# A hybrid diffusion trunk on eight cores: the gate product of the state-space scan moved from VectorE, in place, to GpSimd, into two tiles

## The chip, the cores and the metric

One Trainium2 chip, eight NeuronCores, all running the same program on different data. The time is device microseconds of the slowest core, from one launch to its end. Of each kernel several runs are timed and one more execution is recorded by the profiler.

## What is computed

Two trunk layers, each with a mixer of three parallel head groups and a gated MLP with a short convolution. The change touches one of the three groups, the bidirectional state-space scan (6 heads, state 128, head width 64). Cut to what matters:

```
# both directions, chunks of tokens; q = C, k = B, v = x * dt, log_a = dt * A
decay    = exp(cumsum differences inside the chunk, masked)
scores   = (q k^T) * decay
o_intra  = scores @ v
o_inter  = (q @ S_prev) * exp(cum)          # S_prev: state before the chunk
y        = o_intra + o_inter (forward) + the same (backward) + D * x
y_ssd    = rmsnorm(y * silu(z), ssd_norm_g)
```

The product `y * silu(z)` of the last line, 384 values for each token, is the step that the change moves. The rmsnorm behind it takes the mean square of this product over the 384 values.

## The kernel before

Each core holds six segments of 256 tokens, worked off in two groups, (layer, 0) with four segments and (layer, 1) with two. There are two layers, so four passes in all: (0, 0), (0, 1), (1, 0), (1, 1). Each pass goes through retention, the projections and convolutions of the middle, the state-space scan, the output projection, the second norm and the MLP. A scan works on chunks of 128 tokens: eight chunks (`nch = 8`) in group 0, four in group 1, so 24 chunks in the kernel.

Every engine has its own program, with its instructions in an order written out by hand. Engines meet only at semaphores (`tick` counts one up when an instruction has finished, `at` names the value to wait for), and an instruction that waits holds everything behind it on its engine.

For chunk c of a scan:

- GpSimd (`pool_ssdscan`, L1877) first makes `Vs` for the state pass. Then, for each chunk, it makes the table X(c) (L1897, one instruction for each direction, 768 values a partition) once TensorE has read the one before (`pe_sE` of c - 1, there is one X tile), and then the table V(c) (L1902, two instructions, 384 values each, into one of two tiles). In pass (0, 0) it also issues some weight loads (L504) behind V.
- TensorE (`pe_ssdscan`, L868) turns X(c) into decay exponents (`decay`, L893, f32, eight matmuls, called E below), makes the scores (L898), the read of the state (L919) and, once VectorE's `As(c)` and GpSimd's V(c) are there, the chunk's output (L931, L932). Behind that stands the transpose of chunk c - 1 (`turn`, L904). In group 1 a unit of 22 to 24 matmuls of the other group's down projection (L629) is put in at chunks 0 and 3.
- ScalarE (`act_ssdscan`, L1307) makes `Wd = exp(...)` from E (`weights`, L1327). When the gate product of chunk c is ready, it makes the mean square, its root and the scaled copy `unb` (L1345 to L1353). After the transpose it writes the result to `ycT` (`out`, L1332).
- VectorE (`dve_ssdscan`, L1674) makes, in this order: the scaled state part into the tile `ti` (L1720), the add of the chunk's output (L1725), the add of the two directions (L1727), the gate product in place (L1729), then for chunk c + 1 the masked scores `Sm` (L1704, two) and their product with `Wd`, `As` (L1711, two). There is one tile `ti`, so L1720 of chunk c waits until ScalarE has made `unb` of chunk c - 1.

The output projection (L998) starts when `ycT` of the last chunk is written. The loads of some of its weights (`load_next`, L487) wait for the same point.

Of the kernel before, what the change touches and what calls it, by code (L numbers as in the profile page):

```python
# [135 lines left out]
def emit(known):  # L136
# [22 lines left out]
    with ExitStack() as st:  # L159
# [47 lines left out]
        def layout0():  # L207
# [86 lines left out]
            Z.A = [AR.alloc(f"As{i}", [128, 2, 6, 128], BF16) for i in range(2)]  # L294
            Z.un = [AR.alloc(f"unb{i}", [128, 384], BF16) for i in range(2)]
            assert AR.top <= gates
            AR.release(own)
            Z.t = [AR.alloc(f"ti{i}", [128, 2, 384], F32) for i in range(1)]
            Z.ss = AR.alloc("ss", [128, 2], F32)
            Z.jk = AR.alloc("junk", [128, 384], BF16)  # L300
            B.lru, B.ssd = U, Z
            AR.release(top)
# [15 lines left out]
        def layout1(low):  # L318
# [70 lines left out]
            AR.release(vs)  # L389
            Z.t = [AR.alloc(f"ti{i}", [128, 2, 384], F32) for i in range(1)]  # L390
            assert AR.top <= conv
            AR.release(conv)
# [13 lines left out]
            AR.release(top)  # L406
            Z.Sbf = AR.alloc("Sbfs", [128, nch, 2, 384], BF16)

            AR.release(top)
# [77 lines left out]
        def load_next(q, e, count):  # L487

            for _ in range(count):
                i = load_free.n  # L490
                pl, _, pname = order[i]
                s = slot_of[i]
                if before[i] >= 0:
                    j = place[used[before[i]]]
                    q.wait_ge(*at(USER[order[j][2][0]], "piece", j))
                if opens[i]:
                    ol, og = opens[i]
                    last = (7, 3)[og]
                    q.wait_ge(*at("act_syc", ol, og, last))
                    q.wait_ge(*at("dve_st", ol, og, last, "u"))  # L500
                    q.wait_ge(*at("act_un", ol, og, last))
                    q.wait_ge(*at("out_lru", ol, og))
                off, nk, ncols = POFF[pname]
                e.dma_start(out=wbuf[s][:, 0:nk * ncols], in_=wpk_d[pl][:, off:off + nk * ncols]).then_inc(*tick(f"w{s}", i, by=16))  # L504
                load_free.n += 1
# [801 lines left out]
        def act_ssdscan(q, e, l, g, Z, nch, seg0):  # L1307
# [28 lines left out]
            for c in range(nch):  # L1336
                if c + 1 < nch:
                    weights(c + 1)
                if c > 0:
                    out(c - 1)  # L1340
                u = Z.t[0][:, 0, :]
                q.wait_ge(*at("dve_st", *K, c, "u"))
                if c > 0:
# [330 lines left out]
        def dve_ssdscan(q, e, l, g, Z, seg0, nseg):  # L1674
# [40 lines left out]
            for c in range(nch):  # L1715
                t = Z.t[0]
                q.wait_ge(*at("pe_sI", *K, c))
                if c > 0:
                    q.wait_ge(*at("act_un", *K, c - 1))
                e.tensor_tensor(out=six(t[:]), in0=pair(pd[3])[:, :, 0:384].rearrange("p d (a b) -> p d a b", a=6), in1=bc(Z.sm[:, 0, :, c, :].unsqueeze(3), [128, 2, 6, 64]), op=ALU.mult).then_inc(*tick("dve_st", *K, c, 0))  # L1720
# [6 lines left out]
                e.tensor_tensor(out=t[:, 0, :], in0=t[:, 0, :], in1=t[:, 1, :], op=ALU.add).then_inc(*tick("dve_st", *K, c, 2))  # L1727
                q.wait_ge(*at("dve_st", *K, c, 2))
                e.tensor_tensor(out=t[:, 0, :], in0=t[:, 0, :], in1=Z.SZ[:, c, :], op=ALU.mult).then_inc(*tick("dve_st", *K, c, "u"))  # L1729
                if c + 1 < nch:  # L1730
# [146 lines left out]
        def pool_ssdscan(q, e, l, g, Z, nch):  # L1877
# [13 lines left out]
            if g == 1:  # L1891
                load_free(q, e, rank[l, 0, ("dn", 5)])
            for c in range(nch):
                if c > 0:
# [3 lines left out]
                ins.then_inc(*tick("pool_X", *K, c))  # L1898
                if c >= 2:
                    q.wait_ge(*at("pe_so", *K, c - 2))  # L1900
                for d in range(2):
                    ins = e.tensor_tensor(out=six(Z.V[c % 2][:, d, :]), in0=six(Z.XS[:, c, :]), in1=bc(Z.dt[:, d, c, :].unsqueeze(2), [128, 6, 64]), op=ALU.mult)  # L1902
                ins.then_inc(*tick("pool_V", *K, c))
                if K == (0, 0) and 3 <= c < 6:
                    load_free(q, e, rank[1, 0, ("ada", c - 3)])

        def pool_small(q, e):
# [232 lines left out]
```

## Time and profile before

| | |
|---|---|
| median of 3 timed runs | 1857.47 us (1857.47 to 1875.55) |
| the profiled execution | 1861.87 us |
| its span, slowest core (core 1) | 1860.3 us |
| spans of the eight cores | 1835.8 to 1860.3 us |
| busy shares | TensorE 77%, VectorE 67%, ScalarE 49%, GpSimd 20% |

The span runs from the first to the last instruction of a core; what lies around it is 1861.87 - 1860.3 = 1.6 us. The four scans take 74.0, 48.6, 73.5 and 48.6 us of the span, from the first X to the last write of `ycT`. A busy share is a mean over stages that have different limits, so the profile is read stage by stage. In the traces PE is TensorE, DVE is VectorE, ACT is ScalarE and POOL is GpSimd.

### The profile page before, as it was taken

The numbers are of one execution on the slowest core, as the hardware profiler recorded it, in microseconds if no ns is written. First come the engines' busy times: TensorE is split into PE (matmuls) and PEld (weight loads), VectorE is DVE, ScalarE is ACT, GpSimd is POOL, SyncE is SP. The second block draws the span as 40 slices with busy tenths as digits, with TensorE's granted clock in tenths as the row PEclk, the third lists the DMA queues.
The fourth block names the chain that finished last, engine by engine and source line by source line (L and its number), as shares of the span: only waits on it lengthen the run. The fifth ranks groups of instructions, "written<-read, shape, count | busy, mean of one in ns | idle before, by whom it ended". The sixth has DMA issues, their size and how long they took to land.

```text
span 1860.3 us, 29933 instructions; the slowest of 8 cores (1835.8 to 1860.3 us)
## 1 busy us (share of the span) xinstructions
PE 1431.0 (77%) x10338; PEld 945.2 (51%) x10338; DVE 1237.7 (67%) x1902; ACT 904.4 (49%) x1518; POOL 377.6 (20%) x410
## 2 busy tenths in 40 slices
PE   0666844776998988689895784467699898867987
PEld 0334532435886544348653453243588754533863
DVE  1676477837998346749865747874799934674874
ACT  1533663436555446345643367433655554633562
POOL 1442005710000200510034200571000020061000
PEclk9978976988999989799997897688899999978999
DMA  9967311363423331289736630105442334127965
GB/s 184 171 105 125 70 23 43 58 101 70 92 55 68 64 69 20 50 138 175 126 68 102 122 72 7 43 1 90 81 92 36 61 71 75 34 50 112 163 116 164
DMA packets 49956, 156.52 MB, mean 84 GB/s; under 512 B 13840, under 2 KB 21904, under 8 KB 40592
## 3 DMA queue, kind: packets, MB, share of 16 engines
q0 software_dynamic: 27072, 130.65, 41.0%
q1 hardware_dynamic: 22736, 23.96, 4.1%
q8 instruction: 86, 1.41, 0.3%
q14 instruction: 62, 0.51, 0.1%
HBM read 271.83 MB, written 13.39 MB: 153 GB/s over the span
## 4 chain that ended last, share of the span: by engine, by line
PE 35%; DVE 25%; issue 17%; DMA 8%; ACT 7%; POOL 5%; SPq 1%; DVEq 1%; POOLq 0%; ACTq 0%
PE psd L629 10%; DVE uacc L1835 10%; DMA wbuf<-wpk 6%; DVE actT L1825 5%; PE psd L998 4%; PE psd L893 4%; PE psd L666 2%; PE psd L833 2%; POOL X L1897 2%; PE psd L702 2%; PE psd L1023 2%; PE psd L769 2%; DMA xT<-xT 2%; DVE cacc L1587 2%; PE psd L778 1%
## 5 line engine op out<-in xcount | busy, mean ns | idle before, releaser
L1023 PE MATMUL psd<-h2T,wbuf 128*128 128x258 bf16 x4224 | 480.2, 275 | 33.6 <-DVE h2T L1556 28.9
L1023 PEld LDWEIGHTS psd<-h2T,wbuf 128*128 128x128 bf16 x4224 | 409.4, 98 | 105.0 <-issue 43.3
L504 POOL DMA_DIRECT2D wbuf<-wpk x168 | 90.0, 538 | 1156.7 <-PE psd L1023 495.5
L629 PE MATMUL psd<-actT,wbuf 128*128 128x512 bf16 x1056 | 243.1, 389 | 24.0 <-DVE uacc L1837 20.7
L1396 ACT ACTIVATE uacc<-psd,pk 128x512 f32<-128x512 f32 x264 | 195.8, 770 | 45.3 <-PE psd L1023 44.5
L1837 DVE SCALAR_TENSOR_TENSOR uacc<-psd,pk,uacc 128x512 f32<-128x512 f32 x264 | 198.2, 751 | 28.5 <-DVE uacc L1835 1.4
L1835 DVE SCALAR_TENSOR_TENSOR uacc<-psd,pk,uacc 128x512 f32<-128x512 f32 x264 | 196.6, 745 | 26.4 <-ACT uacc L1396 26.4
L1778 DVE SCALAR_TENSOR_TENSOR xT<-psd,modT,xT 128x512 f32<-128x512 f32 x96 | 71.8, 748 | 198.5 <-PE psd L629 115.4
L629 PEld LDWEIGHTS psd<-actT,wbuf 128*128 128x128 bf16 x1056 | 105.1, 100 | 152.8 <-issue 38.5
L1384 ACT ACTIVATE uacc<-uacc 128x512 f32<-128x512 f32 x132 | 83.4, 632 | 191.7 <-DVE uacc L1837 191.6
L893 PE MATMUL psd<-X,cmat 128*128 128x384 f32 x192 | 95.2, 656 | 39.9 <-POOL X L1897 39.9
L666 PE MATMUL psd<-wbuf,hT 128*128 128x384 bf16 x576 | 106.8, 336 | 18.2 <-ACT hT L1100 10.7
L1587 DVE SCALAR_TENSOR_TENSOR cacc<-psd,pk,cacc 128x512 f32<-128x512 f32 x126 | 92.7, 748 | 15.6 <-ACT cacc L1222 6.5
L998 PE MATMUL psd<-ycT,wbuf 128*128 128x512 bf16 x384 | 97.9, 408 | 5.7 <-ACT ycT L1332 5.7
L833 PE MATMUL psd<-hT,wbuf 128*128 128x259 bf16 x672 | 96.3, 307 | 2.8 <-ACT gi L1211 2.7
L1825 DVE TENSOR_TENSOR actT<-uacc,uacc 128x512 bf16<-128x512 f32 x132 | 90.1, 683 | 1.2 <-ACT uacc L1384 1.2
L893 PEld LDWEIGHTS psd<-X,cmat 128*128 128x128 f32 x192 | 47.2, 258 | 74.8 <-issue 65.5
L1897 POOL TENSOR_TENSOR X<-cmat,laT 128x768 f32<-128x768 f32 x48 | 77.2, 1627 | 37.7 <-PE psd L893 37.6
L666 PEld LDWEIGHTS psd<-wbuf,hT 128*128 128x128 bf16 x576 | 55.5, 101 | 52.7 <-issue 23.6
L833 PEld LDWEIGHTS psd<-hT,wbuf 128*128 128x128 bf16 x672 | 71.5, 109 | 19.6 <-issue 3.4
L1887 POOL TENSOR_TENSOR Vss<-XStok,dte 128x384 bf16<-128x384 bf16 x48 | 43.1, 922 | 134.4 <-DVE dte L1641 127.3
L998 PEld LDWEIGHTS psd<-ycT,wbuf 128*128 128x128 bf16 x384 | 39.5, 104 | 57.9 <-issue 18.7
(218 smaller groups left out, 2111.4 us busy)
## 6 DMA issues: line engine op xcount, KB each, us to landing
wbuf<-wpk POOLq DMA_DIRECT2D x72, 1024.0 KB, 14.7
wbuf<-wpk POOLq DMA_DIRECT2D x32, 704.0 KB, 8.0
wbuf<-wpk POOLq DMA_DIRECT2D x24, 768.0 KB, 8.2
wbuf<-wpk POOLq DMA_DIRECT2D x32, 256.0 KB, 6.1
xT<-xT SPq DMA_DIRECT2D x24, 256.0 KB, 22.2
yT<-yo SPq DMA_DIRECT2D x24, 256.0 KB, 2.1
o_ssd<-Sst SPq DMA_DIRECT2D x24, 192.0 KB, 2.0
wbuf<-wpk POOLq DMA_DIRECT2D x8, 512.0 KB, 7.7
```

The source lines that it names most:

```text
L629: ins = e.matmul(out=ps[bank][:, :], lhsT=wv[:, kc, :], rhs=bufs[g].actT[:, kc, tb * 512:(tb + 1) * 512], start=(kc == 0), stop=(kc == 21))
L666: ins = e.matmul(out=ps[i % 5][:, 0:384], lhsT=chunk(hT, kc, c), rhs=wv[:, kc, :], start=(kc == 0), stop=(kc == 7))
L833: ins = e.matmul(out=pair(pd[x % 3])[:, s2, 0:259], lhsT=wv[:, kc, (fc % 4) * 128:(fc % 4 + 1) * 128], rhs=hT[:, kc, 2 * p + s2, 0:259], s ...
L893: ins = e.matmul(out=ps[2 * own + half][:, 0:384], lhsT=STRICT[d], rhs=Z.X[:, d, 3 * half:3 * half + 3, :].rearrange("p a b -> p (a b)"), ...
L998: ins = e.matmul(out=ps[1 + i % 5][:, :], lhsT=wv[:, kc, :], rhs=B.ycT[:, kc, tb * 512:(tb + 1) * 512], start=(kc == 0), stop=(kc == 7))
L1023: ins = e.matmul(out=pair(pd[u % 4])[:, s2, 0:258], lhsT=wv[:, kc, j * 128:(j + 1) * 128], rhs=B.h2T[:, kc, 2 * p + s2, :], start=(kc == 0 ...
L1396: e.activation(out=ua[:], in_=pair(pd[u % 4])[:, :, 1:257], func=AF.Identity, scale=pk[:, l, wc:wc + 1], bias=pk[:, l, wb:wb + 1]).then_in ...
L1587: ins = e.scalar_tensor_tensor(out=ca[:], in0=x3[:, :, tap:tap + 256], scalar=pk[:, l, wc + tap:wc + tap + 1], in1=ca[:], op0=ALU.mult, op ...
L1825: e.tensor_tensor(out=B.actT[:, i // ntb, (i % ntb) * 512:(i % ntb + 1) * 512].rearrange("p (a b) -> p a b", a=2), in0=B.uacc[(2 * i + 1) ...
L1835: e.scalar_tensor_tensor(out=ua[:], in0=u3[:, :, 0:256], scalar=pk[:, l, wc:wc + 1], in1=ua[:], op0=ALU.mult, op1=ALU.add).then_inc(*tick( ...
L1837: e.scalar_tensor_tensor(out=ua[:], in0=u3[:, :, 2:258], scalar=pk[:, l, wc + 2:wc + 3], in1=ua[:], op0=ALU.mult, op1=ALU.add).then_inc(*t ...
L1897: ins = e.tensor_tensor(out=Z.X[:, d, :, :], in0=bc(TRI[d].unsqueeze(1), [128, 6, 128]), in1=bc(Z.la[:, d, c, :].unsqueeze(2), [128, 6, 12 ...
```

## The change

GpSimd makes the gate product, from `ti` and the gate `SZtok`, into one of two new tiles `u0` and `u1` (384 f32 values a partition each, placed where nothing else lives during the scan). VectorE no longer makes it. On GpSimd's program the product of chunk c - 2 stands between X(c) and V(c), and those of the last two chunks stand behind the last V. It waits for VectorE's add of that chunk and, because there are two tiles, for ScalarE's reading of the chunk two before. ScalarE reads `u` in place of `ti`. VectorE's L1720 waits for GpSimd's product of the chunk before it, where it waited for ScalarE.

```
@@ pool_ssdscan
+            def gate(c):
+                q.wait_ge(*at("dve_st", *K, c, 2))
+                if c >= 2:
+                    q.wait_ge(*at("act_un", *K, c - 2))
+                e.tensor_tensor(out=Z.u[c % 2][:], in0=Z.t[0][:, 0, :], in1=Z.SZ[:, c, :], op=ALU.mult).then_inc(*tick("pool_u", *K, c))
+
             for c in range(nch):
                 ...
                 ins.then_inc(*tick("pool_X", *K, c))
                 if c >= 2:
+                    gate(c - 2)
+                if c >= 2:
                     q.wait_ge(*at("pe_so", *K, c - 2))
                 ...
                 ins.then_inc(*tick("pool_V", *K, c))
                 ...
+            gate(nch - 2)
+            gate(nch - 1)
@@ dve_ssdscan
                 if c > 0:
-                    q.wait_ge(*at("act_un", *K, c - 1))
+                    q.wait_ge(*at("pool_u", *K, c - 1))
                 ...
-                q.wait_ge(*at("dve_st", *K, c, 2))
-                e.tensor_tensor(out=t[:, 0, :], in0=t[:, 0, :], in1=Z.SZ[:, c, :], op=ALU.mult).then_inc(*tick("dve_st", *K, c, "u"))
@@ act_ssdscan
-                u = Z.t[0][:, 0, :]
-                q.wait_ge(*at("dve_st", *K, c, "u"))
+                u = Z.u[c % 2][:]
+                q.wait_ge(*at("pool_u", *K, c))
@@ load_next
-                    q.wait_ge(*at("dve_st", ol, og, last, "u"))
+                    q.wait_ge(*at("pool_u", ol, og, last))
```

## Rows read from the trace of the kernel before

**Rows 1.** Busy time by engine over the span, from the page.
```profile
PE 1431.0 (77%) x10338; PEld 945.2 (51%) x10338; DVE 1237.7 (67%) x1902; ACT 904.4 (49%) x1518; POOL 377.6 (20%) x410
```

**Rows 2.** Chain that ended last, pass (0, 0), in order of time: start, us, what.
```profile
350.07 0.57 DVE ti L1725
350.73 1.37 DVE ti L1727
...
353.12 0.75 DVE Sm L1704 x2
354.03 1.84 DVE As L1711 x2
...
378.34 0.57 DVE ti L1729
379.05 0.63 ACT junk L1345 x2
```

**Rows 3.** Timeline of GpSimd, pass (0, 0), TensorE at full clock: start, us, what.
```profile
341.84 2.89 POOL L1897 TENSOR_TENSOR X<-cmat,laT 128x768 f32<-128x768 f32 x2 [1.57 <-PE psd L893]
...
347.97 3.70 POOL L1897 TENSOR_TENSOR X<-cmat,laT 128x768 f32<-128x768 f32 x2 [0.49 <-PE psd L893]
351.64 2.24 POOL L1902 TENSOR_TENSOR V<-XStok,dtT 128x384 bf16<-128x384 bf16 x2
...
354.91 3.71 POOL L1897 TENSOR_TENSOR X<-cmat,laT 128x768 f32<-128x768 f32 x2 [0.49 <-PE psd L893]
```

**Rows 4.** Timeline of VectorE over the same stretch and the scan's end.
```profile
347.09 1.83 DVE L1711 TENSOR_TENSOR As<-Sm,Wd 128x768 bf16<-128x768 f32 x2 [0.17 <-DVE Sm L1704]
...
350.73 1.36 DVE L1727 TENSOR_TENSOR ti<-ti 128x384 f32<-128x384 f32 x1
352.19 1.00 DVE L1729 TENSOR_TENSOR ti<-ti,SZtok 128x384 f32<-128x384 f32 x1
353.12 0.74 DVE L1704 TENSOR_TENSOR Sm<-psd,cmat 128x256 f32<-128x256 f32 x2
...
377.68 0.56 DVE L1727 TENSOR_TENSOR ti<-ti 128x384 f32<-128x384 f32 x1
378.34 0.56 DVE L1729 TENSOR_TENSOR ti<-ti,SZtok 128x384 f32<-128x384 f32 x1
```

**Rows 5.** Groups of GpSimd instructions by line: count, busy us, mean ns.
```profile
L1861 POOL TENSOR_TENSOR Vs<-Vtok,rend 128x384 bf16<-128x384 bf16 x48 | 38.5, 833 | 28.3 <-PE psd L689 14.6 <-ACT Vtok L1154 13.6
L1871 POOL TENSOR_TENSOR Qs<-QT,rdec 128x768 bf16<-128x768 bf16 x16 | 26.8, 1702 | 24.8 <-PE psd L751 24.7
```

**Rows 6.** L1871 by itself: ns min/median/max; its operands are two full tiles.
```profile
L1871 POOL TENSOR_TENSOR Qs<-QT,rdec x16: 1634/1647/2094, 125.9 to 1054.7; 128x768 bf16<-128x768 bf16 x16
```

**Rows 7.** Timelines of GpSimd, VectorE and TensorE, pass (0, 0), TensorE at half clock.
```profile
334.10 2.90 POOL L1897 TENSOR_TENSOR X<-cmat,laT 128x768 f32<-128x768 f32 x2 [2.71 <-PE psd L893]
336.95 2.24 POOL L1902 TENSOR_TENSOR V<-XStok,dtT 128x384 bf16<-128x384 bf16 x2
339.15 1.12 POOL L504 DMA_DIRECT2D wbuf<-wpk  x2
...
336.37 1.05 DVE L1727 TENSOR_TENSOR ti<-ti 128x384 f32<-128x384 f32 x1
...
337.25 4.43 PE L893 MATMUL psd<-X,cmat 128*128 128x384 f32 x8 [1.39 <-POOL X L1897]
...
351.93 2.82 PE L893 MATMUL psd<-X,cmat 128*128 128x384 f32 x8 [1.02 <-POOL X L1897]
```

**Rows 8.** Timeline of GpSimd, pass (1, 0).
```profile
1221.83 2.89 POOL L1897 TENSOR_TENSOR X<-cmat,laT 128x768 f32<-128x768 f32 x2 [2.71 <-PE psd L893]
...
1227.95 3.71 POOL L1897 TENSOR_TENSOR X<-cmat,laT 128x768 f32<-128x768 f32 x2 [1.02 <-PE psd L893]
```

**Rows 9.** Timelines of GpSimd, VectorE and TensorE, pass (0, 1).
```profile
766.74 2.90 POOL L1897 TENSOR_TENSOR X<-cmat,laT 128x768 f32<-128x768 f32 x2 [2.85 <-PE psd L893]
772.80 2.00 POOL L1902 TENSOR_TENSOR V<-XStok,dtT 128x384 bf16<-128x384 bf16 x2 [3.17 <-PE psd L932]
775.46 3.61 POOL L1897 TENSOR_TENSOR X<-cmat,laT 128x768 f32<-128x768 f32 x2 [0.66 <-PE psd L893]
...
773.56 0.56 DVE L1727 TENSOR_TENSOR ti<-ti 128x384 f32<-128x384 f32 x1
...
780.83 4.49 PE L893 MATMUL psd<-X,cmat 128*128 128x384 f32 x8
```

**Rows 10.** VectorE hands to GpSimd, pass (0, 0): the producer and its reader.
```profile
290.42 0.25 DVE L1641 TENSOR_TENSOR dte<-dtT,smT 128x96 f32<-128x96 f32 x1
...
290.82 2.40 POOL L1887 TENSOR_TENSOR Vss<-XStok,dte 128x384 bf16<-128x384 bf16 x3 [27.76 <-DVE dte L1641]
```

More of the change, by code:

```diff
@@ L295, in layout0 @@
             Z.un = [AR.alloc(f"unb{i}", [128, 384], BF16) for i in range(2)]
+            Z.u = [AR.alloc("u0", [128, 384], F32)]
             assert AR.top <= gates
@@ L300, in layout0 @@
             Z.jk = AR.alloc("junk", [128, 384], BF16)
+            Z.u.append(AR.alloc("u1", [128, 384], F32))
+            assert AR.top <= own + 6144
             B.lru, B.ssd = U, Z
@@ L390, in layout1 @@
             Z.t = [AR.alloc(f"ti{i}", [128, 2, 384], F32) for i in range(1)]
+            Z.u = [AR.alloc("u0", [128, 384], F32)]
             assert AR.top <= conv
@@ L407, in layout1 @@
             Z.Sbf = AR.alloc("Sbfs", [128, nch, 2, 384], BF16)
+            Z.u.append(AR.alloc("u1", [128, 384], F32))
+            assert AR.top <= yc
             AR.release(top)
```

## The prediction

> **What bounds the kernel now.** Over the whole span TensorE is busy 77%, VectorE 67% and GpSimd 20% [rows 1]. These means say little here, because the change lives in the four scans only. They take 74.0 + 48.6 + 73.5 + 48.6 = 244.7 us, 13% of the span. So I read the chain of waits inside a scan next, and then the timelines of GpSimd and VectorE side by side.
>
> The chain through the second half of pass (0, 0) runs on VectorE: the add with the state part, the add of the two directions, the masks, `As`, over and over [rows 2]. TensorE is at full clock there: E takes 2.82 us, where it took 4.43 us at half clock [rows 7]. One chunk takes from X at 347.97 to X at 354.91, 6.94 us [rows 3].
>
> What the reader should see is that the durations in this stretch are stretched. The add of the two directions takes 1.36 us here and 0.56 us at the scan's end, where GpSimd is idle; the product takes 1.00 and 0.56 us [rows 4]. The 1.36 us end at 352.09, which is 0.42 us after the X pair ends at 351.67 [rows 3, 4]. X itself takes 3.70 us for a pair that starts while `As` is running (347.09 to 348.92), and 2.89 us where it does not [rows 3, 4]. So a VectorE instruction with both operands in SBUF and a GpSimd instruction do not run together: the later one waits for the earlier one to end. The Trainium skill, SBUF — State Buffer, section "Who interferes with whom", says that the two engines share one read path and that whichever starts first keeps it for its whole instruction. The trace agrees: 0.42 us after the other's end, each time.
>
> From this comes the account that I use, the time in which this shared path is held in one chunk. X pair: 351.67 - 348.86 (the end of `As`) = 2.81 us. From 351.67 to the end of V at 353.88 are 2.21 us, of which the add and the product hold 0.42 each, so the V pair holds 1.37. `As` pair: 1.83 less 0.14 (what 0.56 is above 0.42) = 1.69. Sum 2.81 + 0.42 + 0.42 + 1.37 + 1.69 = 6.71 of the 6.94 us [rows 3, 4]. In this stretch the path that both engines share is full to within 0.23 us, whoever makes the product.
>
> **Part one: the product leaves VectorE.** It is 24 instructions. On VectorE each one is worth 0.93 us where it is stretched (352.19 to 353.12) and 0.66 us where it is not. On the shared path it gives back 0.42 us [rows 4].
>
> **Part two: the product comes to GpSimd.** No row of the trace shows it. The low end is `Vs`, 384 values against a broadcast operand, 0.83 us [rows 5]. The high end is X or `Qs` for 768 values, 1.65 us, since the product's operands are two full tiles and one is f32 [rows 6]. I take the low side. `Qs` also has two full tiles and takes 1.65 us where an X instruction, with its broadcasts, takes half of 2.90, 1.45. That is 13% more, so 0.83 x 1.13 = 0.93 us, of which about 0.80 hold the path. The Trainium skill, GPSIMD Engine Reference, section "Elementwise — side-by-side cycle accounting", gives 4497 ns for an add of 2048 f32 values; by its slope 384 values would be an estimated 0.84 us, and the sum below would be 0.1 us a chunk less.
>
> **Part three: stretches at full clock.** The path is held 6.71 - 0.42 + 0.80 = 7.09 us a chunk. That is already above 6.94, and with the 0.23 us that were not used before it is 7.32. So such a chunk gets 0.15 to 0.38 us longer; I take 0.28. I count five: three in pass (0, 0) and two in pass (1, 0), where the intervals are 6.9 to 7.0 us. Five by 0.28 is +1.4 us. The shorter VectorE chain is worth nothing there, since the next late thing is the path.
>
> **Part four: stretches at half clock.** An interval is 7.8 us, and X pair, E and the handovers set it: X at 334.10, E at 337.25, X again at 341.84 [rows 3, 7]. The product of chunk 1 can start when both X (337.00) and the add (337.42) are done, at about 337.6. It ends at 338.5. The V pair behind it ends by 340.2, or by 341.0 if half of `As` comes in between. Two load issues (1.12 us) stand behind V in this one interval, and with them GpSimd is free between 341.3 and 342.1, where X could start at 341.84. So the cover is 0.5 us at best and lacks 0.3 us at worst. Without the loads it is over a microsecond, and these chunks cost nothing.
>
> **Part five: group 1.** Here the moved product stops GpSimd's queue. In pass (0, 1) X ends at 769.64, but the add of chunk 0 ends at 774.12, because a unit of the down projection stands ahead of it. V(2) ran at 772.80; it now stands behind the product (774.3 to 775.2) and ends near 776.8. X(3), which began at 775.46, moves by 1.4 us. Its reader is E at 780.83, while X ended at 779.07 and a handover takes 0.26 us, so the slack is 1.5 us [rows 9]. It is just hidden. If TensorE comes to that point sooner, it is not. I take 0.
>
> **Part six: the ends of the scans.** The last product has no cover. Before, from the end of the add (378.24) to ScalarE (379.05) were 0.81 us [rows 2, 4]. Now it is a handover to GpSimd, 0.15 us [rows 10], the product, 0.93, and a handover to ScalarE, which no row shows; I take 0.2, bounded by 0.05 and 0.4. That is 1.28, so +0.47 us, four times: +1.9. Against it, VectorE runs with GpSimd idle in the interval ahead of the last chunk and saves 0.66 us there. It counts twice in group 0 (-1.3). In group 1 a unit of the down projection stands between, and I take half, -0.7.
>
> **Part seven: waits.** L1720 now waits for GpSimd's product in place of ScalarE's copy. In the steady stretch the product ends over 2 us ahead of it. The loads behind the scan wait for the last `ycT` anyway. Both cost nothing.
>
> **Sum.** +1.4 + 1.9 - 1.3 - 0.7 = +1.3 us on the profiled execution's 1861.87 us, so 1863.2. The median stands 4.4 us below the profiled execution, so I predict 1857.47 + 1.3 = 1858.8, rounded to 1859 us. This is within 1%, and 1% (18.6 us) is about what a measurement of this kernel can tell from no change.
>
> **The rivals.**
>
> *The shorter VectorE chain shows (faster).* If `As` slips in between two GpSimd instructions, X is no longer held up by it, and the interval at full clock falls to the loop of X and E. Rows show such intervals: 1221.83 to 1227.95, 6.12 us [rows 8]. This gives 6.94 - 6.12 = 0.82 us in five chunks, -4.1, with -0.1 from the ends (1.9 - 1.3 - 0.7) in all -4.2: 1853 us. For it speaks that VectorE is the chain's engine [rows 2]. Against it speaks the account of the path, 6.71 of 6.94. If the path did not matter at all, the bound is 24 x 0.93 = 22 us, and nothing in the rows supports that. Chance 0.20.
>
> *GpSimd's queue becomes the bound (slower).* The product waits for VectorE's add, and V and the next X wait behind it. In a full-clock chunk after the X pair: 0.42 for the add, 0.2, 0.93, a V pair of 1.61 with both `As` in between (1.69), then X 2.81. That is 7.66, +0.7 a chunk over five, +3.6. In group 1 the 1.4 us come out, twice, +2.8. The ends stay at -0.1, and the loads in pass (0, 0) add 0.3. In all +6.6: 1864 us. It decides from the point at which V(c) ends after TensorE has finished E(c). Chance 0.20.
>
> *The product on GpSimd costs like X (slower).* At 1.65 us it adds 0.7 us more in each of the 24 chunks where nothing covers it, up to 17 us: 1876 us at the most, and with the cover at half clock about 1868. Chance 0.05.
>
> *TensorE's clock falls otherwise.* An E at half clock is 1.6 us longer than one at full clock [rows 7], and the granted clock changes several times in each scan. A shift of the stretches by a few microseconds may turn two to four of them either way, 3 to 6 us. It adds to every case and has a chance of its own of 0.07, as the cause that decides.
>
> *The change does nothing.* If the product were not on the path before or after, 1857. Chance 0.03.
>
> **How the numbers follow.** The forecast has 0.45, with its own range of 1856 to 1862. The range is 1850 to 1867: it reaches down past 1853 and up past 1864 with the clock's few microseconds, and leaves out the X-like price. Faster by over 1% needs 18.6 us, which is nearly the bound of 22: 0.02. Slower by over 1% needs the X-like price nowhere covered: 0.04. Within 1%: 0.94.
>
> **What would show it.** The product on GpSimd should take 0.83 to 0.95 us alone. The intervals between X pairs at full clock should be 7.1 to 7.3 us, not 6.1. Between the last add and ScalarE's square there should be 1.2 to 1.3 us. VectorE's add in the steady stretch should still be stretched, and `As` more often than before. In group 1, V(2) should begin near 2.4 us later while E(3) stays. I am wrong if the intervals settle near 6.2 us, or if X starts late behind V at half clock too.

## The result: slower, 1.0099 [1.0074, 1.0125], and the profile after

The changed kernel takes 1885.41 us in the median, beside 1862.65 us for the kernel before on the same chip. The ratio is 1.0099, with a 95% interval of [1.0074, 1.0125]. That is some 18 us, where +1.3 us were forecast, and it lies outside the range. A part of the executions of either kernel was disturbed and is left out of the ratio, which is why the two medians are 23 us apart.

The page of the kernel after, busy time by engine, on its slowest core, which is core 4:

```profile
PE 1448.7 (77%) x10286; PEld 955.8 (51%) x10338; DVE 1231.9 (65%) x1878; ACT 903.4 (48%) x1518; POOL 408.2 (22%) x434
```

The shares of busy time stay nearly where they were [rows 1]. GpSimd has 24 instructions and 31 us more, VectorE 24 fewer and only 6 us less. Of the chain that ended last, VectorE had 25% and GpSimd 5% on core 1 before, and 24% and 7% on the same core after: over the whole span little moved. The next thing to read is the length of a scan, on one core. The windows of core 1 over passes (0, 0) and (0, 1); the columns are length, the busy times of the five engines, granted clock, DMA share and GB/s. The kernel before:

```profile
301.20:375.20 74.00, 46.87 (x404) 29.82 (x404) 58.40 (x73) 30.98 (x74) 52.39 (x43) 0.80 0.26 58
746.60:795.20 48.60, 33.69 (x189) 18.63 (x189) 36.10 (x41) 15.35 (x36) 24.89 (x20) 0.79 0.20 45
```

The kernel after:

```profile
301.20:381.30 80.10, 50.95 (x416) 32.30 (x414) 56.74 (x65) 31.24 (x79) 56.69 (x45) 0.73 0.21 44
746.80:797.20 50.40, 33.36 (x188) 18.14 (x185) 30.32 (x34) 16.15 (x40) 26.79 (x21) 0.77 0.12 29
```

Pass (0, 0) is 6.1 us longer on this core, and TensorE's granted clock in it fell from 0.80 to 0.73. The mean over all eight cores is less a matter of chance. By it the four scans went from 245.3 to 258.0 us: +4.3, +1.7, +4.1 and +2.5, in all +12.7.

Inside a chunk, GpSimd's timeline shows what happens (core 1, pass (0, 0), after; it answers to [rows 3]; columns are start, us, what, and in brackets the idle time before with what ended it):

```profile
343.41 2.89 POOL L1908 TENSOR_TENSOR X<-cmat,laT 128x768 f32<-128x768 f32 x2 [0.55 <-PE psd L899]
346.93 0.91 POOL L1902 TENSOR_TENSOR u<-ti,SZtok 128x384 f32<-128x384 f32 x1 [0.62 <-DVE ti L1733]
347.80 3.04 POOL L1915 TENSOR_TENSOR V<-XStok,dtT 128x384 bf16<-128x384 bf16 x2
350.79 0.59 POOL L510 DMA_DIRECT2D wbuf<-wpk  x1
351.41 2.90 POOL L1908 TENSOR_TENSOR X<-cmat,laT 128x768 f32<-128x768 f32 x2
354.94 0.91 POOL L1902 TENSOR_TENSOR u<-ti,SZtok 128x384 f32<-128x384 f32 x1 [0.63 <-DVE ti L1733]
```

VectorE over the same stretch (answers to [rows 4]):

```profile
345.67 1.06 DVE L1733 TENSOR_TENSOR ti<-ti 128x384 f32<-128x384 f32 x1
346.65 0.74 DVE L1710 TENSOR_TENSOR Sm<-psd,cmat 128x256 f32<-128x256 f32 x2
347.56 2.60 DVE L1717 TENSOR_TENSOR As<-Sm,Wd 128x768 bf16<-128x768 f32 x2 [0.17 <-DVE Sm L1710]
```

TensorE's E over the same stretch (answers to the last line of [rows 7]):

```profile
346.56 2.82 PE L899 MATMUL psd<-X,cmat 128*128 128x384 f32 x8 [1.40 <-POOL X L1908]
...
354.56 5.46 PE L899 MATMUL psd<-X,cmat 128*128 128x384 f32 x8 [2.42 <-POOL X L1908]
```

The reader should see four things. The X pair ends at 346.30, and VectorE's add, which had stood ready since 345.67, ends 0.43 us later, at 346.73: it was held until X was through. GpSimd in turn stands for 0.62 us for this add. Behind the product, the V pair takes 3.04 us where it took 2.24 [rows 3], since both `As` run against it (2.60 where it was 1.83 [rows 4]). And X begins at 351.41, though E had read the last table at 349.38: 2.0 us late, where before X began 0.15 us after E. The interval between two X pairs is 0.63 + 0.87 + 2.99 + 0.62 on top of X's 2.89, which makes 8.00 us. It was 6.94 [rows 3]. The next E waits 2.42 us for its table and then runs at half clock, 5.46 us.

The chain of waits through the same chunk (core 1, after; it answers to [rows 2]) has changed engines:

```profile
345.67 1.07 DVE ti L1733
...
346.94 0.13 POOL u L1902
...
347.80 1.63 POOL V L1915 x2
...
350.79 0.59 POOL wbuf L510
...
351.41 2.91 POOL X L1908 x2
...
354.56 5.47 PE psd L899 x8
```

Before, this chain ran along VectorE; now, after the add, it is GpSimd's queue in its order, and then E. By line, on core 1, the kernel before:

```profile
L1902 POOL TENSOR_TENSOR V<-XStok,dtT 128x384 bf16<-128x384 bf16 x48 | 56.3, 1191 | 10.2 <-PE psd L932 10.2
L1711 DVE TENSOR_TENSOR As<-Sm,Wd 128x768 bf16<-128x768 f32 x48 | 52.8, 1141 | 8.3 <-ACT Wd L1327 4.8 <-DVE Sm L1704 3.5
```

And after (busy us, mean ns of one, idle time before with its releaser):

```profile
L1915 POOL TENSOR_TENSOR V<-XStok,dtT 128x384 bf16<-128x384 bf16 x48 | 67.3, 1421 | 0.0
L1902 POOL TENSOR_TENSOR u<-ti,SZtok 128x384 f32<-128x384 f32 x24 | 24.7, 1031 | 52.8 <-DVE ti L1733 52.8
L1717 DVE TENSOR_TENSOR As<-Sm,Wd 128x768 bf16<-128x768 f32 x48 | 62.4, 1339 | 8.3 <-ACT Wd L1333 4.8 <-DVE Sm L1710 3.5
```

The product itself takes 24.7 us of GpSimd, and its wait for VectorE 52.8 us, of which the waits behind the last V cost the queue nothing. V and `As`, whose own work did not change, take 11.0 and 9.6 us more. The X pairs, which no longer start against `As`, take 5.0 us less (77.2 and 72.2 us on this core).

Is it so in every chunk? For this I took all intervals between two X pairs on the eight cores and parted them by the clock of the E in between (an E of over 3.6 us is "slow"). "X behind E" is the mean time from E's end to the next X:

| | intervals before | us | X behind E | intervals after | us | X behind E |
|---|---|---|---|---|---|---|
| group 0, fast E | 47 | 6.48 | 0.16 | 37 | 7.56 | 1.57 |
| group 0, slow E | 65 | 8.49 | 0.15 | 75 | 8.40 | 0.16 |
| group 1, fast E | 16 | 8.62 | 0.15 | 16 | 11.27 | 2.82 |
| group 1, slow E | 32 | 8.24 | 0.15 | 32 | 8.29 | 0.15 |

Where E is slow, GpSimd's queue is done ahead of it and X follows as before. Where E is fast, the queue is later than E. In group 0 that is, for each core, 37 x 1.08 / 8 = 5.0 us for the intervals that stayed fast and 10 x (8.40 - 6.48) / 8 = 2.4 us for the ten that turned slow, less 65 x 0.09 / 8 = 0.7: 6.7 of the 8.4 us by which the scans of group 0 grew. The rest, 1.8 us, lies behind the last X, whose E was fast in all 16 cases before and is slow in all 16 after. The scans of group 1 grew by the other 4.2 us: their one interval with a fast E gave 2.65 us each, and their ends gave a part back.

### The profile page after: what moved, and what is told of

It is laid out like the page before. It is cut to its first block, busy times and chain, and to the rows that moved or that the text cites. A ratio compares the mean times of both kernels' runs of the same rounds, so it can differ in the third digit from the quotient of the medians.

```text
span 1883.9 us, 29897 instructions; the slowest of 8 cores (1847.5 to 1883.9 us)
## 1 busy us (share of the span) xinstructions
PE 1448.7 (77%) x10286; PEld 955.8 (51%) x10338; DVE 1231.9 (65%) x1878; ACT 903.4 (48%) x1518; POOL 408.2 (22%) x434
## 4 chain that ended last, share of the span: by engine, by line
PE 41%; DVE 21%; issue 16%; DMA 7%; POOL 7%; ACT 7%; SPq 1%; DVEq 1%; POOLq 0%; ACTq 0%; another core or an unknown queue 0%
PE psd L635 10%; DVE uacc L1839 8%; PE psd L1029 6%; DMA wbuf<-wpk 5%; PE psd L1004 5%; PE psd L899 4%; DVE actT L1829 4%; POOL X L1908 3%; PE psd L672 2%; PE psd L839 2%; PE psd L708 2%; DMA xT<-xT 2%; PE psd L775 2%; DVE cacc L1593 1%; PE psd L784 1%
## 5 line engine op out<-in xcount | busy, mean ns | idle before, releaser
L1029 PE MATMUL psd<-h2T,wbuf 128*128 128x258 bf16 x4224 | 493.7, 280 | 31.6 <-DVE h2T L1562 28.8
L1029 PEld LDWEIGHTS psd<-h2T,wbuf 128*128 128x128 bf16 x4224 | 416.3, 99 | 109.5 <-issue 42.3
L635 PE MATMUL psd<-actT,wbuf 128*128 128x512 bf16 x1031 | 245.5, 397 | 24.7 <-DVE actT L1829 19.8
L899 PE MATMUL psd<-X,cmat 128*128 128x384 f32 x192 | 100.4, 686 | 51.8 <-POOL X L1908 51.8
L839 PEld LDWEIGHTS psd<-hT,wbuf 128*128 128x128 bf16 x672 | 71.6, 109 | 20.4 <-issue 4.2
L1908 POOL TENSOR_TENSOR X<-cmat,laT 128x768 f32<-128x768 f32 x48 | 72.5, 1531 | 21.5 <-PE psd L899 21.4
```

The source lines that it names most:

```text
L635: ins = e.matmul(out=ps[bank][:, :], lhsT=wv[:, kc, :], rhs=bufs[g].actT[:, kc, tb * 512:(tb + 1) * 512], start=(kc == 0), stop=(kc == 21))
L839: ins = e.matmul(out=pair(pd[x % 3])[:, s2, 0:259], lhsT=wv[:, kc, (fc % 4) * 128:(fc % 4 + 1) * 128], rhs=hT[:, kc, 2 * p + s2, 0:259], s ...
L899: ins = e.matmul(out=ps[2 * own + half][:, 0:384], lhsT=STRICT[d], rhs=Z.X[:, d, 3 * half:3 * half + 3, :].rearrange("p a b -> p (a b)"), ...
L1029: ins = e.matmul(out=pair(pd[u % 4])[:, s2, 0:258], lhsT=wv[:, kc, j * 128:(j + 1) * 128], rhs=B.h2T[:, kc, 2 * p + s2, :], start=(kc == 0 ...
L1908: ins = e.tensor_tensor(out=Z.X[:, d, :, :], in0=bc(TRI[d].unsqueeze(1), [128, 6, 128]), in1=bc(Z.la[:, d, c, :].unsqueeze(2), [128, 6, 12 ...
```

## The experiments

For each kernel the mean over the eight cores of the four scans' length is given beside the time, since the change lives there. Two executions of the same changed kernel gave 258.0 and 258.3 us for it, so a difference of one or two microseconds in the sum can be read, and hardly less. Each row has one trace. Of the 128 E of group 0 on the eight cores, the column "slow E" gives those at half clock in pass (0, 0) and in pass (1, 0), of 64 each.

| kernel | four scans, us | against before | slow E | time, ratio [95%] |
|---|---|---|---|---|
| before | 245.3 | | 34, 31 | |
| changed | 258.0 | +12.7 | 46, 45 | 1.0099 [1.0074, 1.0125] |
| changed, again | 258.3 | +13.0 | 45, 45 | 1.0083 [1.0060, 1.0106] |
| tiles only | 245.3 | -0.1 | 32, 32 | 1.0008 [0.9991, 1.0025] |
| before + read-path load on GpSimd | 255.6 | +10.3 | 47, 45 | 1.0057 [1.0038, 1.0075] |
| before + two memsets on GpSimd | 250.5 | +5.1 | 40, 45 | no ratio |
| changed, product behind V | 248.0 | +2.7 | 36, 41 | 1.0010 [0.9957, 1.0062] |
| changed, half the product | 246.8 | +1.5 | 42, 29 | 0.9974 [0.9938, 1.0009] |
| before + matmuls | 241.3 | -4.1 | 22, 18 | 1.0002 [0.9958, 1.0046] |
| changed + matmuls | 252.1 | +6.7 | 36, 25 | 1.0051 [1.0014, 1.0088] |
| before, V on ScalarE | 244.7 | -0.7 | 37, 34 | 0.9991 [0.9965, 1.0016] |
| the same + matmuls | 242.3 | -3.1 | 20, 24 | 0.9978 [0.9966, 0.9989] |
| changed, V on ScalarE | 236.7 | -8.6 | 32, 39 | 0.9966 [0.9953, 0.9980] |
| the same + matmuls | 231.5 | -13.9 | 24, 20 | 0.9938 [0.9920, 0.9956] |

**The changed kernel again.** No edit.

> The changed kernel once more, for the spread of its scans. In the first trace the four scans grew by 4.3, 1.7, 4.1 and 2.5 us in the mean of the eight cores, 12.7 us in all. Theory Q (GpSimd's queue is the bound: the product waits for VectorE's add, and V and the next X stand behind it) and theory P (the shared path alone) both expect the same growth again to within 2 us, 11 to 15 us, and a time 12 to 20 us above the kernel before. If the growth is a matter of TensorE's clock in one execution (theory C), the scans' sum falls back below 8 us.

The scans' cost repeats (+3.8, +2.5, +4.2, +2.4). What does not repeat is a second difference of the first profile: outside the scans it was 4.6 us longer in the mean, nearly all of it on cores 4 and 5 in the MLP stage behind scan (0, 1). A window of core 4 there, after:

```profile
841.00:921.00 80.00, 80.00 (x607) 65.76 (x605) 66.81 (x94) 40.79 (x58) 4.56 (x9) 0.81 0.71 123
```

And before:

```profile
830.00:910.00 80.00, 74.80 (x643) 62.69 (x642) 73.98 (x110) 45.08 (x69) 6.33 (x12) 0.98 0.88 152
```

The granted clock was 0.81 against 0.98, in a stage that the change does not touch. Run again, the rest of the kernel is 0.1 us shorter than before. So these 4.6 us belong to that one execution, and the 12.7 to the change.

**Tiles only.** VectorE makes the product as before, but into `u0` and `u1`; ScalarE reads them, and L1726 waits for the product in place of ScalarE.

```
@@ dve_ssdscan
-                e.tensor_tensor(out=t[:, 0, :], in0=t[:, 0, :], in1=Z.SZ[:, c, :], op=ALU.mult)...
+                e.tensor_tensor(out=Z.u[c % 2][:], in0=t[:, 0, :], in1=Z.SZ[:, c, :], op=ALU.mult)...
```

> The product stays on VectorE but is written to the two new tiles, and ScalarE reads those. Only the tiles and the looser waits of the change are left. Theories Q and P expect nothing: scans within 1.5 us of the kernel before in their sum, ratio 0.997 to 1.003. If the new tiles or their waits cost something by themselves, the sum grows by over 3 us.

The scans stay at 245.3 us, and the time too. The tiles are worth nothing. The wait of L1726 is here for VectorE's own product; that it costs nothing with GpSimd's product either is read from the trace of the changed kernel, where all 43.2 us of idle time before L1726 on core 1 were ended by TensorE. So part seven held, and all of the cost is in the product's new engine and place.

**A load on GpSimd without a wait.** The kernel before, with one more product on GpSimd between X and V that waits for no one, of `XStok` and the gate. There are 16 of them, as the trace counts them, not the 18 of the expectation.

```
@@ pool_ssdscan
+            def extra(c):
+                e.tensor_tensor(out=Z.u[c % 2][:], in0=Z.XS[:, c, :], in1=Z.SZ[:, c, :], op=ALU.mult)
+                if c >= 2:
+                    extra(c - 2)
```

> The kernel before, with one more product of 384 values on GpSimd between X(c) and V(c), of two tiles that are long there (XStok and SZtok), into a tile that nobody reads; it waits for nothing, and VectorE still makes the real product. GpSimd is as busy as in the change and reads SBUF, but never waits for the add. There are 18 such products and not 24 (none behind the last V). Theory P (the shared path is full, 6.71 of 6.94 us, and gets 0.8 us more) expects full-clock intervals of 7.5 to 7.7 us and the scans' sum 4 to 9 us up. Theory Q (the wait of 0.6 us for the add, and the V pair then meeting both As) expects less than the change, under 4 us, since the wait is gone and E covers the rest.

The scans of group 0 get 7.0 and 3.2 us longer, those of group 1 not at all. Both theories missed. Theory P wanted full-clock intervals of 7.5 to 7.7 us; they are 6.53 us in the mean (34 of them), hardly above the 6.48 of the kernel before. Theory Q wanted less than 4 us in all. GpSimd, core 1, this kernel:

```profile
334.11 2.90 POOL L1906 TENSOR_TENSOR X<-cmat,laT 128x768 f32<-128x768 f32 x2 [1.75 <-PE psd L899]
336.96 1.22 POOL L1900 TENSOR_TENSOR u<-XStok,SZtok 128x384 f32<-128x384 bf16 x1
338.15 1.93 POOL L1913 TENSOR_TENSOR V<-XStok,dtT 128x384 bf16<-128x384 bf16 x2
...
341.15 2.91 POOL L1906 TENSOR_TENSOR X<-cmat,laT 128x768 f32<-128x768 f32 x2
344.01 0.91 POOL L1900 TENSOR_TENSOR u<-XStok,SZtok 128x384 f32<-128x384 bf16 x1
```

VectorE and TensorE beside the last two of these lines:

```profile
339.44 6.30 DVE L1717 TENSOR_TENSOR As<-Sm,Wd 128x768 bf16<-128x768 f32 x2 [0.17 <-DVE Sm L1710]
...
346.10 0.26 PE L937 MATMUL psd<-V,As 128*128 128x64 bf16 x2 [5.58 <-DVE As L1717]
```

Here is where most of the cost in pass (0, 0) comes from. GpSimd makes X and the product without a gap, and one `As` instruction of VectorE stands until both are through: it ends at 345.74, 0.82 us after the product. The pair takes 6.30 us in place of 1.83, TensorE waits 5.58 us for it, and the next E, which stands behind this on TensorE's program, comes late. It is so on seven of the eight cores. This one interval has 12.07 us in the mean of all where it had 8.06, 4.0 of the 7.0 us. In the changed kernel no such thing happens: none of its pairs of `As` takes over 3.1 us. Its product waits for VectorE's add first, which is the likely reason, and was not tested. The prediction took it that whichever of the two engines starts first keeps the path. Here the second `As` began at 340.81 by the trace and X at 341.15, and it was `As` that was held. So this kernel is not the changed kernel without its wait, but one with a loss of its own.

**Two memsets there.** The same place is held by two memsets, which read nothing.

```
+                for i in range(2):
+                    ins = e.memset(ap=Z.u[i][:], constant=0.0)
```

> The same as the kernel with one more product on GpSimd, but in place of the product two memsets of 384 f32 values each, some 0.7 to 0.9 us in all, which read nothing. It takes GpSimd's time but not the shared read path. Theory P expects almost nothing, under 2 us in the scans' sum. If it is the time on GpSimd's queue that counts, the growth is near that of the kernel with the read.

GpSimd, core 1, this kernel:

```profile
346.64 0.76 POOL L1903 MEMSET u<- 128x384 f32 x2
347.38 1.87 POOL L1917 TENSOR_TENSOR V<-XStok,dtT 128x384 bf16<-128x384 bf16 x2
```

The two memsets hold the queue for 0.76 us, where the reading product held it for 0.91 to 1.22. The scans pay +3.4 and +1.8 us in group 0, half of the price of the reading product, and nothing in group 1. That is more than theory P allowed (under 2 us) and less than the price of the product. An `As` is shut out here too, on core 1 while X is made from 332.73 to 335.64:

```profile
331.01 5.45 DVE L1717 TENSOR_TENSOR As<-Sm,Wd 128x768 bf16<-128x768 f32 x2 [0.17 <-DVE Sm L1710]
```

It ends at 336.46, 0.82 us after X and beside the memsets, which run until 336.35 and did not hold it. The same interval grew by 2.3 us, of the 3.4. So in group 0 an instruction between X and V costs something whether it waits or not, but in both kernels mostly by another way than in the change. How much of the change's own 8.4 us in group 0 is due to the shared path these two do not show. The cost of the real change in group 1 (+1.7 and +2.5) is absent in both.

**The product behind V.** The changed kernel, with two lines in another place.

```
@@ pool_ssdscan, for each chunk
                 ins.then_inc(*tick("pool_X", *K, c))
-                if c >= 2:
-                    gate(c - 2)
                 ...
                 ins.then_inc(*tick("pool_V", *K, c))
+                if c >= 2:
+                    gate(c - 2)
```

> The changed kernel with GpSimd's product of chunk c - 2 behind V(c) and not ahead of it, so V no longer stands behind the wait for VectorE's add. Theory Q (the 0.62 us wait and the V pair pushed into both As make GpSimd the bound) expects full-clock intervals to fall from 7.4 to 8.0 us to 6.9 to 7.4 and the scans' growth from 12.7 to between 4 and 8 us. Theory K (TensorE waits longer in each chunk, its granted clock is at half more often, and E at half clock is 1.6 us longer) expects the share of E at half clock in group 0 to fall back from 46 of 64 toward 34 in the same measure as the intervals. Theory P (the shared path alone) expects no change from the order, 11 to 13 us.

GpSimd, core 1, this kernel:

```profile
345.09 2.89 POOL L1908 TENSOR_TENSOR X<-cmat,laT 128x768 f32<-128x768 f32 x2 [0.91 <-PE psd L899]
347.95 1.92 POOL L1913 TENSOR_TENSOR V<-XStok,dtT 128x384 bf16<-128x384 bf16 x2
349.84 1.62 POOL L1902 TENSOR_TENSOR u<-ti,SZtok 128x384 f32<-128x384 f32 x1
351.40 0.59 POOL L510 DMA_DIRECT2D wbuf<-wpk  x1
```

This is the experiment that decides. The same instructions, on the same engines, with the same waits, and 10.0 of the 12.7 us are gone, more than the 5 to 9 that theory Q expected: 5.2 in group 0, 4.7 in group 1 (whose scans stand at -0.5 and 0.0). Theory P alone, which expected no change from the order, is out. The product itself looks worse, 1.62 us with `As` against it, and the pair of `As` takes 3.03 us there, longer than the 2.60 of the change, but nobody is waiting for the product, V directly follows X (1.92 us in place of 3.04), and the product finds its add done. Slow E of group 0 fell from 91 to 77; before they were 65. What remains, 2.7 us, is all in group 0. In its intervals with a fast E, X still begins 0.56 us after E's end in the mean, where it was 0.16 before and 1.57 in the change.

**Half the product.** Only columns 0 to 191 are made, and ScalarE reads them twice. Half of the gate product is left out.

```
@@ pool_ssdscan
-                e.tensor_tensor(out=Z.u[c % 2][:], in0=Z.t[0][:, 0, :], in1=Z.SZ[:, c, :], op=ALU.mult)
+                e.tensor_tensor(out=Z.u[c % 2][:, 0:192], in0=Z.t[0][:, 0, 0:192], in1=Z.SZ[:, c, 0:192], op=ALU.mult)
```

> The changed kernel with the product over 192 of the 384 columns only; ScalarE reads these twice, so its work is the same. The other half of the product is left out. The wait and the order stay, only GpSimd's time for the product falls from 0.91 to about 0.5 us. If the time on GpSimd is paid in each chunk, 24 x 0.4 = 9.6 us of the 12.7 come back at most; theory Q expects 6 to 9 us back, since group 1 and the ends pay it too. If the waits are what costs (0.62 us and the place ahead of V), under 4 us come back.

The product fell from 0.91 to 0.55 us, V from 3.04 to 2.33, and 11.2 us came back, more than the 6 to 9 that were expected. In a full-clock chunk the queue lost 0.36 us by the product and 0.71 by V, and slow E follow the gaps: pass (1, 0) has 29 of them where the changed kernel has 45. A cost read per microsecond of product is therefore not a constant here. The wait for the add and the order are those of the change, and only 1.5 us are left of the 12.7. So neither the wait nor the order costs by itself. What fits both experiments is that X and V come late when wait, product and V together last longer than what TensorE does meanwhile; a shorter product and another order both make that rarer.

**TensorE kept busy, before and after.** Eight matmuls whose result nobody reads fill the gap before E in the inner chunks of group 0.

```
@@ pe_ssdscan, behind turn(c - 1), group 0, chunks 1 to nch - 2
+                    for _ in range(8):
+                        e.matmul(out=ps[1][:, 256:512], lhsT=identb[:], rhs=Z.BCT[:, 2, 0:256], start=True, stop=True)
```

> The kernel before, with eight matmuls of 128x256 values that nobody reads behind the transpose on TensorE, in the chunks 1 to 6 of group 0, where TensorE waits for X. They are about 0.9 us at full clock. Theory K expects E at half clock in fewer chunks than 31 to 34 of 64, each worth up to 1.6 us of interval, so the two group 0 scans 2 to 6 us shorter. If the clock isn't moved by them, the scans stay the same or get up to 2 us longer.

> The changed kernel with the same eight matmuls. Theory K expects the gap to the kernel before with the same matmuls to shrink in group 0 from 8.4 us (4.3 + 4.1) to what GpSimd's queue alone costs, 3 to 5 us. Theory Q without K expects the gap to stay at 8 us or over, whatever the clock does.

TensorE, core 1, in the kernel before with these matmuls (L938):

```profile
353.95 1.04 PE L938 MATMUL psd<-BCT,identb 128*128 128x256 bf16 x8
355.92 2.82 PE L893 MATMUL psd<-X,cmat 128*128 128x384 f32 x8
```

Slow E of group 0 fall from 65 to 40 before and from 91 to 61 after. A slow E is 1.6 us longer [rows 7], so on the eight cores that is 25 x 1.6 / 8 = 5.0 and 30 x 1.6 / 8 = 6.0 us. Measured in the scans of group 0 were 4.1 and 8.4 - 2.3 = 6.1. The price of a slow E and their count carry this within a microsecond. By the same sum the 91 - 65 = 26 more slow E of the change itself would be 5.2 us. This can't be set beside the 5.0 us of the intervals that stayed fast, as the two together are more than the 8.4 us that group 0 pays: the 16 at the scans' ends would be 3.2 us by it, and what lies behind the last X grew by 1.8. But the gap between before and after did not close to the expected 3 to 5 us: in group 0 it is 6.5 with the matmuls and 8.4 without, since after still has 61 slow E to 40. The clock makes the delay dearer; it is not what starts it. Group 1, where no matmuls were added, pays 4.3 us as before. No gain of time could be measured for the kernel before with matmuls: outside the scans it was 5.4 us longer in that execution.

**V on ScalarE, without and with the change.** V is taken from GpSimd and made by twelve scaled copies of 64 values.

```
@@ act_ssdscan, one chunk ahead, behind out(c - 1)
+                for d in range(2):
+                    for h in range(6):
+                        e.activation(out=Z.V[c % 2][:, d, h * 64:(h + 1) * 64], in_=Z.XS[:, c, h * 64:(h + 1) * 64], func=AF.Copy, scale=Z.dt[:, d, c, h:h + 1])
```

> The kernel before with the table V made by ScalarE (twelve copies with a scale for each chunk, put where ScalarE waits for the gate product) and no longer by GpSimd. GpSimd then makes only X, and the shared path loses the V pair's 1.37 us a chunk. Theory P expects full-clock intervals to fall from 6.94 to the loop of X and E, 6.1 to 6.2 us, and the scans' sum to fall by 3 to 7 us. Theory K adds that TensorE waits less and fewer E run at half clock than 34 and 31 of 64. If ScalarE's twelve copies take over 2.5 us a chunk, they push the masks' exponent back and the scans get longer.

> The same, with the eight matmuls that nobody reads behind the transpose on TensorE in group 0, which cut the E at half clock from 65 to 40 of 128. The two gains act on different terms, so they should add: scans 6 to 12 us shorter in the sum, and a time 0.3 to 0.7% below the kernel before.

> The changed kernel, product on GpSimd, with V made by ScalarE. GpSimd's chunk is then X 2.9, the wait 0.6 and the product 0.9, 4.4 us, which fits beside E even at full clock (2.8 us plus handovers). Theory Q expects that nothing is bound by GpSimd any more: X starts within 0.2 us of E's end in all chunks of group 0, and group 1 falls back to 48.6 to 49.2 us, since no V stands behind the product. What is left of the change is the ends (0.45 us a scan) against a VectorE chain that is 0.7 us shorter. If the cost lay in the move itself (ScalarE or VectorE waiting on GpSimd), the growth of 12 us stays.

> The changed kernel with V made by ScalarE and the eight matmuls that nobody reads behind the transpose in group 0. With the product on GpSimd and V on ScalarE the scans took 236.7 us in the mean, 8.6 below the kernel before, with 71 of 128 E of group 0 at half clock. Theory K expects these to fall to 35 to 50 and the group 0 scans to lose 2 to 5 us more, so 232 to 235 us and a time 0.4 to 0.7% below the kernel before. If the shorter chain of VectorE is what binds now and not E, the matmuls change nothing.

ScalarE, core 1, in the changed kernel with V on ScalarE:

```profile
346.14 2.96 ACT L1346 ACTIVATE V<-XStok,dtT 128x64 bf16<-128x64 bf16 x12
```

GpSimd there:

```profile
337.96 2.89 POOL L1921 TENSOR_TENSOR X<-cmat,laT 128x768 f32<-128x768 f32 x2 [2.32 <-PE psd L899]
341.47 0.91 POOL L1915 TENSOR_TENSOR u<-ti,SZtok 128x384 f32<-128x384 f32 x1 [0.62 <-DVE ti L1746]
...
344.08 2.89 POOL L1921 TENSOR_TENSOR X<-cmat,laT 128x768 f32<-128x768 f32 x2 [1.17 <-PE psd L899]
```

On the kernel before, V on ScalarE gives 0.7 us where 3 to 7 were expected: -3.0 in group 0 and +2.3 in group 1. The twelve copies take 2.96 us, more than had been counted, and VectorE waits for ScalarE in turn (7.0 us on core 1 before the scaled state part), because there the product is still in place and `ti` has one buffer. The intervals between X pairs did get shorter, 6.28 us at full clock in the mean, but what lies behind the last X got 4.4 us longer over the four scans. With matmuls the scans are 3.1 us shorter, not 6 to 12.

The third kernel is the counterpart of the one that decides. From V on ScalarE without the change to V on ScalarE with it, the same move of the product is worth 236.7 - 244.7 = -8.0 us, where on the kernel before it cost +12.7. The product still waits 0.62 us for the add and still takes 0.91. That it costs nothing is because nothing that anyone waits for stands behind it: GpSimd is idle for 1.17 us before X, and X begins 0.15 us after E's end, in all four passes. The interval is 344.08 - 337.96 = 6.12 us, the loop of X and E that stood in the prediction as the floor [rows 8]. The gain has another place. X began 0.15 us after E without the move too, and the intervals' sum did not fall (6.14 us at full clock for 6.28, and 71 slow E of 128 in both). Behind the last X the four scans are 9.3 us shorter: VectorE's waits for ScalarE are gone (6.3 of the 7.0 us lay there), since the product leaves `ti`, and the last E of a scan is slow in 5 cases of 32, where it was in 28. About half of the gain is thus what V on ScalarE had cost behind the last X. With matmuls as well (GpSimd, core 1):

```profile
341.49 2.89 POOL L1924 TENSOR_TENSOR X<-cmat,laT 128x768 f32<-128x768 f32 x2 [0.69 <-PE psd L899]
...
347.62 2.89 POOL L1924 TENSOR_TENSOR X<-cmat,laT 128x768 f32<-128x768 f32 x2 [1.17 <-PE psd L899]
...
353.75 2.89 POOL L1924 TENSOR_TENSOR X<-cmat,laT 128x768 f32<-128x768 f32 x2 [1.16 <-PE psd L899]
```

The intervals shown are 6.13 us, which is also the mean of all at full clock in group 0, slow E of group 0 are 44 of 128, and the scans 231.5 us, in the expected 232 to 235 but for half a microsecond. This kernel beats both: 1851.32 us beside 1862.27, 0.9938 [0.9920, 0.9956].

The Trainium skill, Perfetto Trace Analysis, section "Optimizing Scalar/DVE Operations", says that GpSimd and VectorE share a read port, so that handing operations from one to the other might not help. The runs agree for the kernel as it was, and narrow it: the same hand-over lost 12.7 us with V behind the product and gained 8.0 us, most of it at the scans' ends, with V gone from GpSimd.

## Why the prediction was wrong

The forecast was +1.3 us, and the scans alone got 12.7 us longer. By the terms of its sum: the intervals of group 0 gave +6.7 us where +1.4 stood, the ends of group 0 gave +1.8 where -0.4 stood, and group 1 gave +4.2 where +0.2 stood, all of it for its ends. That the ratio still lies within 1% of no change, to which the prediction gave 0.94, owes nothing to this sum.

**Parts two and seven held, and one and six in part.** The product on GpSimd alone takes 0.91 us (0.93 was forecast). The waits and tiles cost nothing. The product did leave VectorE, 20.4 us on core 1, but `As` took 9.6 of them back. From the last add to ScalarE's square there are 1.26 to 1.30 us (1.28). ScalarE at the end of pass (0, 0), core 1, which answers to the last lines of [rows 2, 4]:

```profile
377.70 0.52 ACT L1351 ACTIVATE junk<-u 128x384 bf16<-128x384 f32 x1 [1.33 <-POOL u L1902]
```

Of the saving ahead of the last chunk, 0.66 us in each pass of group 0 was right (0.5 to 0.8), and the half of it in group 1 was nothing (5.98 us before and after). That is 0.7 us in the sum. What part six left out is the last E at half clock.

**Part three failed: "I take 0.28".** (A slip in its account, `As` ending at 348.86 where its row gives 348.92, is too small to matter.) It treated the shared path as a sum: so much is held, so the chunk grows by what is added. In the stretch that it read the path was nearly full, but on all eight cores the fast intervals of group 0 are 6.48 us in the mean and not 6.94, and GpSimd's queue is an order, not a sum. The number of fast chunks was about right (five were counted, 47 / 8 = 5.9 are there), and their size wrong: 8.00 us in the chunk shown, not 7.1 to 7.3, and 1.08 more in the mean. Two terms are missing: the 0.62 us for which GpSimd stands behind the add, and a V pair of 3.04 us in place of one that holds the path for 1.37, because the product pushes V into both `As`.

**Part four held as it was put, and missed what feeds it.** "These chunks cost nothing" is what the table shows for a slow E: X begins 0.16 us behind it. But the prediction took the number of such chunks as given. A late X leaves TensorE standing longer (2.42 us in the rows above), and the E behind it runs at half clock: 65 slow E of 128 became 91. The clock was given a chance of 0.07 in either direction; here it went with the delay, in one direction, and on top of it, in both executions of the changed kernel.

**Part five failed: "It is just hidden. If TensorE comes to that point sooner, it is not. I take 0."** TensorE came sooner. GpSimd, core 1, pass (0, 1), after (answers to [rows 9]):

```profile
763.40 2.90 POOL L1908 TENSOR_TENSOR X<-cmat,laT 128x768 f32<-128x768 f32 x2 [1.91 <-PE psd L899]
770.58 0.91 POOL L1902 TENSOR_TENSOR u<-ti,SZtok 128x384 f32<-128x384 f32 x1 [4.28 <-DVE ti L1733]
771.45 3.04 POOL L1915 TENSOR_TENSOR V<-XStok,dtT 128x384 bf16<-128x384 bf16 x2
774.46 3.21 POOL L1908 TENSOR_TENSOR X<-cmat,laT 128x768 f32<-128x768 f32 x2
```

TensorE:

```profile
777.92 5.43 PE L899 MATMUL psd<-X,cmat 128*128 128x384 f32 x8 [3.01 <-POOL X L1908]
```

GpSimd stood 4.28 us for the add. Counted from X(2), X(3) begins 11.06 us later and not 8.72 [rows 9], 2.3 us late where 1.4 were forecast, again because the V pair took 3.04. E(3) waited 3.01 us for it and then took 5.43 us where it had taken 4.49 [rows 9]. With the product behind V, or of half the length in the same place, group 1 is back at the time of before (-0.5 and 0.0, -0.1 and +0.2 us): there X(3) comes 0.25 and 1.57 us later in the mean than before, and the 1.5 us of slack hide this.

**The rival "GpSimd's queue becomes the bound"** named the mechanism and gave it 0.20 and +6.6 us. Its interval of 7.66 us is near the mean of 7.56 that was measured, over the right number of chunks, but it left the clock out: the ten intervals that turned slow, and the last E of each pass. The other rival with weight, the shorter VectorE chain, needed GpSimd to be out of the way. With V on ScalarE the intervals are near its 6.12 us, but they are so (6.28) with the product on VectorE too; so what held them was V on GpSimd, and not VectorE's chain.

**What stays open.** The ratio says 14 to 23 us [1.0074, 1.0125], the scans 12.7; the second set of executions, 1.0083 [1.0060, 1.0106], reaches from 11 to 20 us. The time is that of the slowest of eight cores, the scans' figure is a mean, and whether the difference is more than that was not settled. Why a slow E came in all 16 last chunks (15 in the second trace), and how the 10.0 us of the order split between the 0.62 us wait and V's meeting with both `As`, was not separated either. The share of the clock in the 8.4 us of group 0 is not separated from that of the late X which came with it.

## What to carry to other kernels

Before an instruction is moved to an engine that seems idle, write out that engine's queue and ask what stands behind the new place and who waits for that: the same product cost 12.7 us ahead of V, 2.7 us behind it, 1.5 us ahead of it with half the length, and cost nothing where V was gone. If the moved instruction waits for another engine, put the table that TensorE needs next ahead of it. And cost a delay of TensorE at more than its length: with the longer gaps came 26 more E of 128 at half clock, 1.6 us each.

## What the runs showed of the hardware

- A VectorE instruction with both operands in SBUF can be shut out for several GpSimd instructions in a row. One `As` stood through an X pair and a product and ended 0.82 us after the product, its pair at 6.30 us in place of 1.83. With memsets in the product's place it ended 0.82 us after X, beside the memsets, its pair at 5.45 us: the memsets, which read nothing, did not hold it.
- The time of the V pair depends on what VectorE does meanwhile: 1.92 us in the kernel with the product behind it, 2.24 beside the add and the product of the kernel before [rows 3, 4], 3.04 where both `As` fall against it.
- Matmuls whose result nobody reads, 1.04 us of them in each gap, made the two scans of group 0 shorter: slow E from 65 to 40 of 128, and 4.1 us less. E took 2.82 us behind them; after a wait of 2.42 us it took 5.46.
- Twelve copies of 128x64 on ScalarE take 2.96 us, 0.25 us each, where the two GpSimd instructions for the same values take 1.92.
